# Hybrid encoder block on eight cores: the decay chain laid out with tokens on partitions, its logits' products between those of the first keys, and all first splits on VectorE

### Which function is being tuned?

```python
h = rms_norm(x, norm_mix_w)
z = h @ w_in            # qa, ka, va, qkv_b, a_b, beta_b, gate_b, merge_raw
...
def gated_deltanet(qkv_raw, a_raw, beta_raw, gate_raw, conv_w, a_log, dt_bias, norm_w):
    qkv = jax.nn.silu(causal_short_conv(qkv_raw, conv_w))
    q = l2_normalize(to_chunks(q)) * (B_HEAD_DIM ** -0.5); k = l2_normalize(to_chunks(k)); v = to_chunks(v)
    beta = heads_to_chunks(jax.nn.sigmoid(beta_raw))
    g = heads_to_chunks(-jnp.exp(a_log) * jax.nn.softplus(a_raw + dt_bias))
    o = chunk_gated_delta_rule(q, k, v, g, beta)
...
    # in chunk_gated_delta_rule
    g_cum = jnp.cumsum(g, axis=-1)
    decay = jnp.exp(jnp.where(tri_incl, g_cum[..., :, None] - g_cum[..., None, :], -jnp.inf))
    a_mat = jnp.where(tri_strict, jnp.einsum('bhnid,bhnjd->bhnij', k_beta, k) * decay, 0.0)
    k_dec = k * jnp.exp(g_last[..., None] - g_cum)[..., None]
    q_dec = q * jnp.exp(g_cum)[..., None]
...
x = x + W_out(sigmoid(g_A) * (A @ P_A) + sigmoid(g_B) * (B @ P_B))
x = x + peer_ffn(rms_norm(x, norm_ffn_w), ...)     # gathers 16 experts for each head and token
```

### Which lines change?

The logits are made with tokens on partitions (`ab`: four small products after each of the eight blocks of the first keys), in place of eight products of 16 columns by 512 tokens after the keys. The chain's elementwise steps then run on 128 partitions by 64 elements instead of 16 by 512. The running sum is a product with a triangle of ones (`decay_sums`), the last sum a product with ones, and one transpose (`decay_rows`) gives the rows that go through DRAM. ScalarE copies and exponentiates those rows. GpSimd makes no first split any more: `w_lo` of round 0 and all of `h_lo` are VectorE's. GpSimd scales pair 0's queries before it makes the decay exponents, and ScalarE's exponential of the large decay tile waits for `diff1` alone. The second weight round's DMA is issued in two halves, around the rows' way through DRAM.

```diff
@@ -212,13 +212,19 @@
         osum = sb("osum", [P, 1])
         ovar = sb("ovar", [P, 1])
 
-        rate = sb("rate", [2 * HEADS, 1])
         ROWS = 2 * HEADS
-        scratch = late[0:ROWS, 0].rearrange("p k c -> p (k c)")
-        dx, dax, de, du, dl, resets, inverse, rest = (scratch[:, TOK * n:TOK * n + TOK] for n in range(8))
-        dg = de
-        gc16, gcb_row, dlast = gates[0:ROWS, 0], gates[0:HEADS, 1], dx[0:HEADS]
-        egc_small = sb("egc_small", [HEADS, OWN + NT])
+        scratch = late[:, 0, 3]
+        dx, dax, de, du, dl, inverse, rest, dg = (scratch[:, NT * ROWS * n:NT * ROWS * n + NT * ROWS].rearrange("p (t r) -> p t r", r=ROWS)
+                                                  for n in range(8))
+        decay_consts = scratch[:, 512:672]
+        upto, dt_row, a_log = scratch[:, 512:640], scratch[:, 640:648], scratch[:, 656:672]
+        rate = scratch[:, 672:688]
+        to_turn = scratch[:, 688:728]
+        gcb, gc_last = to_turn[:, 0:NT * HEADS].rearrange("p (t h) -> p t h", h=HEADS), to_turn[:, NT * HEADS:]
+        after_last, beta_log = (scratch[:, 728 + 32 * n:760 + 32 * n].rearrange("p (t h) -> p t h", h=HEADS) for n in (0, 1))
+        turned_rows = late[0:NT * HEADS + HEADS, 0, 3, 800:928]
+        gcb_rows = turned_rows[0:NT * HEADS]
+        gc_own_rows, egc_own_rows = (turned_rows[NT * HEADS:, OWN * n:OWN * n + OWN] for n in (1, 0))
 
         bias = squares[:, 4:8, :]
...
@@ -379,31 +386,31 @@
                     dst, src = to_load[0]
                     sp.dma_start(dst, src).then_inc(ones_in, 16)
...
+            ab_dst, ab_src = to_load[1]
+            sp.dma_start(ab_dst, ab_src).then_inc(ab_in, 16)
             w.load(sp, 0, fresh=True)
-            for dst, src in to_load[1:]:
+            sp.dma_start(decay_consts, decay_dram).then_inc(decay_in, 16)
+            for dst, src in to_load[2:]:
                 sp.dma_start(dst, src).then_inc(consts_in, 16)
...
             for n in (0, 1):
                 small.load(sp, n)
-            w.load(sp, 1)
-            sp.wait_ge(act_decay.sem, act_decay.after("egl"))
-            sp.wait_ge(dve_decay.sem, dve_decay.after("gcb"))
-            sp.dma_start(rows_dram, gcb_row).then_inc(stored, 16)
-            sp.dma_start(own_dram[0:1, 0:HEADS * OWN].rearrange("a (h t) -> (a h) t", t=OWN), gc16[0:HEADS, FROM:TOK]).then_inc(stored, 16)
-            sp.dma_start(own_dram[0:1, HEADS * OWN:2 * HEADS * OWN].rearrange("a (h t) -> (a h) t", t=OWN),
-                         egc_small[:, 0:OWN]).then_inc(stored, 16)
-            sp.dma_start(own_dram[0:1, 2 * HEADS * OWN:].rearrange("a (h t) -> (a h) t", t=NT), egc_small[:, OWN:]).then_inc(stored, 16)
-            sp.wait_ge(stored, 64)
+            w.load(sp, 1, pieces=(0, 1))
+            sp.wait_ge(act_decay.sem, act_decay.after("egc"))
+            sp.dma_start(rows_dram, gcb_rows).then_inc(stored, 16)
+            for n, rows in enumerate((gc_own_rows, egc_own_rows)):
+                sp.dma_start(own_dram[0:1, n * HEADS * OWN:(n + 1) * HEADS * OWN].rearrange("a (h t) -> (a h) t", t=OWN), rows).then_inc(stored, 16)
+            sp.wait_ge(stored, 48)
             rows_of(0)
             sp.dma_start(own_rows[:], own_dram.partition_broadcast(P)).then_inc(rows_in, 16)
+            w.load(sp, 1, pieces=(2, 3))
...
@@ -444,7 +451,14 @@
             def own(name, f):
                 pool.wait_ge(done, pool_front.after(name, f))
 
+            def queries(f):
+                pool.wait_ge(act_front.sem, act_front.after("root_q", f))
+                for x in X:
+                    pool.tensor_tensor(qT[:, x], y_q[:, x], var_q[:, x], ALU.mult).then_inc(pool_q.sem, 1)
+
             def front(f):
+                if f == 0:
+                    queries(f)
                 pool.wait_ge(gc_in, 32 * (f + 1))
                 for x in X:
                     if f:
@@ -461,12 +475,11 @@
                 for x in X:
                     own(f"own{x}", f)
                     pool.tensor_tensor(decay_q[:, x], decay_q[:, x], causal_own, ALU.add).then_inc(done, 1)
-                pool.wait_ge(act_front.sem, act_front.after("root_q", f))
-                for x in X:
-                    pool.tensor_tensor(qT[:, x], y_q[:, x], var_q[:, x], ALU.mult).then_inc(done, 1)
-                for x in X:
-                    own(f"q{x}", f)
-                    pool.tensor_tensor(qdT[:, f % 2, x], qT[:, x], egc_own[:, 2 * f + x], ALU.mult).then_inc(done, 1)
+                if f:
+                    queries(f)
+                for x in X:
+                    pool.wait_ge(pool_q.sem, pool_q.after(f"q{x}", f))
+                    pool.tensor_tensor(qdT[:, f % 2, x], qT[:, x], egc_own[:, 2 * f + x], ALU.mult).then_inc(pool_q.sem, 1)
                 if f == GATES_F + 1:
                     pool.wait_ge(bias_in, 32)
...
@@ -492,16 +505,9 @@
                 for j in range(PAIRS):
                     probs(j)
 
-            for steps in (pool_front, pool_band, pool_asked):
+            for steps in (pool_front, pool_q, pool_band, pool_asked):
                 steps.open(pool)
-            w.lo_first.open(pool)
-            w.low(pool, 0, (0,))
-            for k in BY_POOL:
-                pool.wait_ge(high, k + 1)
-                pool.tensor_tensor(h_lo[:, k, :], h_full[:, k, :], h_hi[:, k, :].bitcast(F32),
-                                   ALU.subtract).then_inc(low["pool"], 1)
-            w.low(pool, 0, range(1, w.n))
-            pool.wait_ge(consts_in, 16 * (len(to_load) - 1))
+            pool.wait_ge(consts_in, 16 * (len(to_load) - 2))
...
@@ -541,10 +547,12 @@
                 for x in X:
                     if x:
                         evacuate("k", x, f, F0, TOK, 0, raw_k[:, x], y_k[:, x])
-                        split(f, x)
+                        if f:
+                            split(f, x)
                     evacuate("q", x, f, F1, BACK + OWN, BACK, raw_q[:, x], y_q[:, x])
-                    if f == 0:
-                        (decays, decay_exps)[x]()
+                if f == 0:
+                    decay_exps()
+                    column_exps()
                 silu("k", 0, f, y_k[:, 0])
                 silu("q", 0, f, y_q[:, 0])
...
@@ -557,6 +565,9 @@
                     act.activation(gate_n[:].rearrange("p j e -> p (j e)"), ps[:, F1, :], ACT.Silu).then_inc(gate_silu, 1)
                 own("silu_q1", f)
                 act.activation(sq_q[:], y_q[:], ACT.Square).then_inc(act_front.sem, 1)
+                if f == 0:
+                    split(0, 0)
+                    split(0, 1)
                 ln_and_exp()
                 evacuate("v", 0, f, F0, TOK, 0, raw_v[:, 0], vT[:, 0])
...
@@ -570,11 +581,10 @@
                 own("ln_q", f)
                 act.activation(var_k[:], var_k[:], ACT.Exp, scale=-0.5).then_inc(act_front.sem, 1)
                 act.activation(var_q[:], var_q[:], ACT.Exp, bias=biases[:, 1:2], scale=-0.5).then_inc(act_front.sem, 1)
-                if f == 0:
-                    column_exps()
                 evacuate("v", 1, f, F0, TOK, 0, raw_v[:, 1], vT[:, 1])
+                act.wait_ge(pool_front.sem, pool_front.after("diff1", f))
+                act.activation(decay[:], decay[:], ACT.Exp)
                 act.wait_ge(pool_front.sem, pool_front.after("masked1", f))
-                act.activation(decay[:], decay[:], ACT.Exp)
                 act.activation(decay_q[:], decay_q[:], ACT.Exp).then_inc(act_front.sem, 1)
                 split(f, 3)
...
@@ -585,28 +595,27 @@
 
             def decays():
                 made = act_decay.sem
-                w.high(act, 0, (2, 3))
                 act.wait_ge(dve_decay.sem, dve_decay.after("neg_abs"))
                 act.activation(de, dax, ACT.Exp).then_inc(made, 1)
                 act.wait_ge(dve_decay.sem, dve_decay.after("e_plus_1"))
                 act.activation(dl, du, ACT.Ln).then_inc(made, 1)
                 act.wait_ge(act_decay.sem, act_decay.after("ln"))
                 act.activation(inverse, dl, ACT.Exp, scale=-1.0).then_inc(made, 1)
-                w.high(act, 1, (0,))
 
             def decay_exps():
                 made = act_decay.sem
-                act.wait_ge(dve_decay.sem, dve_decay.after("gc"))
-                act.activation(egc_small[:, 0:OWN], gc16[0:HEADS, FROM:TOK], ACT.Exp).then_inc(made, 1)
-                act.activation(egc_small[:, OWN:], gc16[0:HEADS, P - 1:TOK:P], ACT.Exp).then_inc(made, 1)
+                act.wait_ge(pe_decay.sem, pe_decay.after("turned"))
+                own = slice(NT * HEADS, NT * HEADS + HEADS)
+                act.copy(gcb_rows, ps[0:NT * HEADS, ROW, P:2 * P]).then_inc(made, 1)
+                act.copy(gc_own_rows, ps[own, ROW, P + OWN:2 * P]).then_inc(made, 1)
+                act.activation(egc_own_rows, ps[own, ROW, P + OWN:2 * P], ACT.Exp).then_inc(made, 1)
 
             def column_exps():
                 made = act_decay.sem
-                act.wait_ge(dve_decay.sem, dve_decay.after("gcol"))
```

(168 more changed lines are left out.)

37 lines of the change are left out of this document (17 added, 20 removed).

### What does the profiler show before the change?

One profiled execution on the slowest core, in us unless ns is written; L12 is line 12 of the kernel. 1 busy time (PEld: TensorE's weight loads), 2 busy tenths in 40 slices (PEclk: granted clock), 3 DMA queues, 4 the chain that ended last, 5 costly groups with the idle time before them and its releaser, 6 DMA issues. The chain is left out here.

```text
span 627.1 us, 8845 instructions; the slowest of 8 cores (615.0 to 627.1 us)
## 1 busy us (share of the span) xinstructions
PE 462.2 (74%) x3320; PEld 288.6 (46%) x3320; DVE 343.3 (55%) x861; ACT 167.4 (27%) x308; POOL 215.3 (34%) x214
## 2 busy tenths in 40 slices
PE   2697999899999999998899887830754444345536
PEld 1354687668876787765676545520210100011101
DVE  3748476468767875753643212485655555564341
ACT  2536542246254425535212131203000100100000
POOL 0431704010404050010100000178788877666800
PEclk9798799999999999999999999985866766666767
DMA  8812984505320631095030497699999999999992
GB/s 232 248 34 74 257 273 158 202 1 180 126 68 2 214 94 64 33 310 196 1 136 1 132 346 233 225 295 324 361 321 321 327 322 331 324 320 317 332 313 78
DMA packets 30842, 127.40 MB, mean 203 GB/s; under 512 B 4408, under 2 KB 5176, under 8 KB 27088
## 3 DMA queue, kind: packets, MB, share of 16 engines
q0 software_dynamic: 18432, 67.12, 32.7%
q1 hardware_dynamic: 12368, 59.72, 29.6%
HBM read 126.54 MB, written 0.28 MB: 202 GB/s over the span
## 5 line engine op out<-in xcount | busy, mean ns | idle before, releaser
L1802 DVE SCALAR_TENSOR_TENSOR pf_product<-query_w,pf_h_rows 128x1024 f32<-128x1024 f32 x57 | 70.0, 1227 | 72.8 <-DMA query_w<-in_down,pf_index 71.0
L1616 PE MATMUL ps<-out_w,pf_spread 128*64 128x512 f32 x160 | 59.1, 882 | 55.9 <-DVE pf_spread L1813 38.4
L1546 POOL DMA_INDIRECT query_w<-in_down,pf_index x57 | 60.6, 1064 | 75.6 <-DVE pf_rest L1765 52.4
L53 PE MATMUL ps<-h_lo,w_hi 128*128 128x512 f32 x160 | 72.2, 451 | 10.5 <-issue 4.3
L55 PE MATMUL ps<-h_hi,w_hi 128*128 128x512 f32 x160 | 64.1, 401 | 0.0
L54 PE MATMUL ps<-h_hi,w_lo 128*128 128x512 f32 x160 | 64.1, 401 | 0.0
L1616 PE MATMUL ps<-pf_up_rest,pf_spread 128*64 128x512 f32 x96 | 35.5, 875 | 34.8 <-DVE pf_spread L1813 25.6
L1616 PEld LDWEIGHTS ps<-out_w,pf_spread 128*64 128x64 f32 x160 | 14.3, 193 | 99.7 <-DVE pf_spread L1813 44.9
L1551 POOL DMA_INDIRECT out_w<-in_up,pf_index x40 | 46.9, 1174 | 12.3 <-issue 11.9
L453 POOL TENSOR_SCALAR late<-late,mb_gcol 128x128 f32<-128x128 f32 x32 | 23.4, 747 | 73.9 <-DMA late<-rows_dram 73.9
L53 PEld LDWEIGHTS ps<-h_lo,w_hi 128*128 128x128 f32 x160 | 30.9, 193 | 27.7 <-issue 16.1
(11 more groups left out here) (279 smaller groups left out, 916.5 us busy)
## 6 DMA issues: line engine op xcount, KB each, us to landing
late<-in_w_small SPq DMA_DIRECT2D x18, 1024.0 KB, 7.8
late<-in_w_kv SPq DMA_DIRECT2D x24, 512.0 KB, 8.5
late<-in_w_proj SPq DMA_DIRECT2D x3, 2048.0 KB, 12.6
out_w<-in_w_out SPq DMA_DIRECT2D x2, 2048.0 KB, 13.8
query_w<-in_w_query SPq DMA_DIRECT2D x2, 2048.0 KB, 25.5
late<-in_w_query SPq DMA_DIRECT2D x2, 2048.0 KB, 18.1
mb_x<-in_xT SPq DMA_DIRECT2D x4, 512.0 KB, 10.0
late<-rows_dram SPq DMA_DIRECT2D x8, 256.0 KB, 5.8
```

The source lines that it names most:

```text
L53: pe.matmul(out, w_hi, x_lo, start=first, stop=False)
L1546: pool.indirect_dma_start(down_slot(n), None, down_dram, rows(n)).then_inc(down_in[n % DOWN_RING], 16)
L1616: ins = pe.matmul(ps[halves[half], bank, part], x, weights[:, columns[half]][:, part], start=first, stop=last)
L1802: dve.scalar_tensor_tensor(out=product[:, n % 2, :], in0=down_slot(n), scalar=1.0, in1=h_rows[:], op0=ALU.mult, op1=ALU.mult, accum_out=do ...
```

### How fast was the old version?

| | |
|---|---|
| median of 3 runs | 628.28 us (625.58 to 628.33) |
| the profiled execution | 628.9 us, span of its slowest core 627.1 us (cores 615.0 to 627.1 us) |
| busy share of the span, core 0 | TensorE 74%, VectorE 55%, GpSimd 34%, ScalarE 27% |
| TensorE busy in 0 to 20, 20 to 30, 30 to 40, 40 to 50 us | 7.44, 6.57, 9.68, 9.19 us |
| TensorE busy in 50 to 60, 60 to 70, 70 to 80, 80 to 90 us | 7.67, 7.65, 10.00, 9.59 us |
| VectorE busy in 20 to 30, 30 to 40, 40 to 50, 50 to 60 us | 9.78, 4.60, 6.77, 7.49 us |
| granted TensorE clock in 20 to 30, 50 to 60, 60 to 70, 70 to 80 us | 0.66, 0.96, 0.53, 1.00 |
| DMA busy share in 30 to 60, 60 to 70, 70 to 80 us | 0.18, 0.68, 1.03 |
| TensorE busy in 130 to 200 and 200 to 340 us | 68.06 of 70, 131.83 of 140 us |
| 400 to 627 us | TensorE 106.83, VectorE 121.54, GpSimd 147.13 us busy, DMA busy share 0.91 |

### What happened to the run time?

The kernel now needs 2.6% more time.

The kernel became slower: 644.86 us median (642.77 to 646.24) against 628.28 us, ratio 1.0265 with a 95% interval of 1.023 to 1.030, so about 16.6 us lost where 7 us were forecast as gained. The profiled execution took 644.28 us, and its slowest core, core 2, has a span of 642.4 us (cores 629.1 to 642.4; before 615.0 to 627.1). All times are of runs in the faster of two states; runs in which the cores showed a lower clock, such as one of the kernel before at 672.31 us, are left out.

The account below looks back on a forecast made before the run. Pair 0's front, with nothing to hide behind, was taken as the bound: 10 to 12 us earlier to the roots, about 5 given back by GpSimd, net 6 to 7 us, so 621.5 us, range 616 to 627.

Parts of the forecast that it names:

- first premise: Front of pair 0: a wait there is paid in full; later TensorE, busy 97% (130 to 200 us), neither wins nor loses it.
- The logits' products hide between the first keys' blocks; second keys 5 to 6 us earlier.: TensorE, first keys: most of the products' 7.04 us hidden while it waits for VectorE's splits; second keys 5 to 6 us earlier.
- The decay chain leaves the gap of 7.4 us ahead of the second keys' taps.: VectorE, between second keys' evacuation (50.0 us) and taps (57.4): most of 7.4 us goes, with 64 elements instead of 512.
- the 10 to 12 us forecast up to the roots: Front of pair 0: sum of the gains up to the roots, which were to come 10 to 12 us earlier.
- GpSimd's new order gives about 5 us back.: GpSimd, pair 0: queries scaled before the differences, about 11 us from roots to decays, losing 5 of the 11 gained.
- The split of `h_lo` on VectorE costs under 1 us.: VectorE, first keys: splitting all eight blocks there costs under 1 us more.
- The strongest rival named: ScalarE's moved splits and serial GpSimd eat the gain, or TensorE's clock falls in a new gap: about 629 us; no separate chance.

### Why was the prediction wrong?

The prediction was 621.5 us (616 to 627), a gain of 7 us, for a kernel that took 644.86 us, 16.6 us more than before. Its main omission, a term that it put at nothing by not naming it: the change also laid the decay rows out in DRAM as 32 rows of 128 tokens, so that each broadcast to 128 partitions moves 512 B runs where it moved 2 KB. **This is the main cause of the measured loss.** The kernel before with this part alone took 647.15 us against 628.12 (ratio 1.0293, 1.0218 to 1.0368), and the changed kernel with this part alone undone took 634.68 us instead of 644.86. The median landing of a 256 KB broadcast went from 5.8 to 9.8 us, and back to 5.9 us when this part was undone. On the way it held up the loads behind: ScalarE waited 12.3 us for a weight piece, and with that piece moved ahead TensorE waited 11.5 us for the next load (641.47 us). The prediction read the diff for engines' work and never costed a transfer.

Its first premise, that a wait in the front of pair 0 is paid in full and later neither won back nor lost, held for this kernel: in medians over the eight cores the first product with the decays came 14.6 us later than before, and the same place of pair 3, some 190 us on, 14.7 us later.

Point by point:

- **"The logits' products hide between the first keys' blocks; second keys 5 to 6 us earlier."** Wrong in sign: the second keys started at 47.77 us instead of 40.77 (9.1 us later in medians over the cores). There was no idle time to hide 7.04 us in: over the 9.9 us of the first keys' products TensorE had been busy for 9.15 us before. And the products took 13.8 us. The granted clock was 0.50 (1.2 GHz) from 20 to 50 us, with TensorE busy for all of 30 to 50 us, where it was 1.00 from 30 us before, so the first keys' own products slowed as well. At the full clock the new form costs no more than the old one: its 64 passes start 0.21 us apart at 0.50, and where they ran at 1.00 they started 0.11 us apart, which makes 7.1 us for all 64 (an estimate). But between the keys the clock stayed at half, and within a single block of these passes it fell to half too. With the products put in one block behind the first keys, the second keys started at 42.92 us and the kernel took 637.11 us, 7.7 us less than the changed kernel's 644.86. This is the second cause. The Trainium skill, TensorE: Matmul & The Clock Gate, section "What's actually happening", says that the array's clock has a half and a full level and follows how busy TensorE has lately been. The two levels agree with this trace (a product of 512 columns starts 0.43 us after the one before it, or 0.23 us). But TensorE was busy for 10.00 of 10 us and stayed at 0.50, so the busy share in the profile alone does not tell the level, and the measurement decides.
- **"The decay chain leaves the gap of 7.4 us ahead of the second keys' taps."** Right as far as the taps: they started 0.03 us after the evacuation. But from the second keys' evacuation to the sums of the first keys' squares only 4.6 us of it arrived (7.6 us where it was 12.2 us, on every core), because ScalarE, as its rows in the trace show, now copies the decay rows ahead of the keys' silu. With the logits' products in one block behind the first keys and the 2 KB runs back, these sums came at 58.2 us in the median over the cores, against 58.6 us before: the 10 to 12 us forecast up to the roots were not there in any kernel.
- **"GpSimd's new order gives about 5 us back."** Right in mechanism, too large: from the roots to the first product with the decays 9.3 us (83.70 to 93.01) against 6.5 before, 2.8 us lost. The two short steps of GpSimd that the sum took from the trace before at 1.80 and 1.58 us took 0.86 and 0.59 us here, and the eight differences 5.83 us where 6.39 had been put in. No run undid this order alone.
- **"The split of `h_lo` on VectorE costs under 1 us."** Held: from the first scaling of the input to the last `h_lo` it took 10.5 us (18.2 to 28.7), before 11.7 us (20.2 to 31.9); TensorE was busy for 9.53 of 10 us from 20 to 30 us, so it hardly waited for it.
- **Not in the sum at all: the weight loads moved behind the broadcasts.** With the 2 KB runs back, ScalarE still waited 7.9 us for a piece that the kernel before had never waited for. With both causes undone it waited 7.0 us, the roots came 3.7 us later than before in medians over the cores, and the kernel took 630.18 us, ratio 1.0041 (1.0003 to 1.0079). So no part of the forecast gain reached the end even then. What the late order costs by itself is read from these waits; no run put it back with both causes undone.
- **The strongest rival named** was ScalarE's splits, GpSimd's order, or the clock in a new gap, at 629 us. The clock was indeed a cause, but in a stretch with no gap, and the broadcasts were missing; the kernel was 16 us slower than even this rival.

The parts do not add exactly: undone alone the two causes give 10.2 and 7.7 us, together 14.7 of 16.6. In the kernel before the 512 B runs cost 19 us, more than in the changed kernel; the traces place 9.5 us of it (median over the cores) before the first product with the decays of pair 0, 5.0 more between there and pair 1, and 3.9 between pairs 1 and 2. What stays open is why the broadcasts are slower: the runs are shorter, four times as many, and 4 KB apart, all eight cores make such reads, and no run separated these. The Trainium skill, DMA: Bandwidth & Descriptors, section "Why small descriptors are slow (HBM only)", names a fixed overhead for each packet. The direction agrees with this trace (256 KB in 9.8 us against 5.8); whether that overhead is the reason no run here shows.

### What carries over to other kernels?

When a diff turns a layout around, follow the tensor to every transfer that reads it and compare the length of the contiguous runs, above all in a broadcast, which repeats them for every partition; then look at what is queued behind it and who waits for that. Work that is to be hidden needs idle time to hide in: read it from the profile before (0.75 of 9.9 us here). Price a matmul at the clock that it will be granted: many products of 16 columns between the full ones went with half the clock for both kinds here, so read the granted clock beside the busy share. A load moved back in the queue has to be counted as a term of its own, even when no engine's work changes. And compare two kernels over all their cores: here the slowest core of one started 2 to 3 us behind its others.

### What did the runs show of the hardware?

- A broadcast of 256 KB to 128 partitions, made by all eight cores, landed in 4.3 to 6.2 us in runs of 2 KB (each core's median, three kernels) and in 6.7 to 11.2 us in runs of 512 B (five kernels). A transfer of 512 or 528 KB queued behind it landed in 7.1 to 10.2 us beside the long runs and in 10.7 to 17.9 us beside the short ones.
- TensorE was granted 0.50 of its clock for 30 us while it was busy for 29.5 of them: three products of 512 columns alternated with eight passes of 16 columns. With the short passes in one block behind the full ones the clock was 0.84 from 20 to 30 us, fell to 0.50 within the block with TensorE busy throughout, and rose again at about 47 us among full products.
- fp32 passes of 16 columns with a weight load of 128 columns each started 0.11 us apart at a granted 1.00 and 0.21 us apart at 0.50. 64 of them took 13.8 us between the keys and 10.1 us in one block; 16 passes of 512 columns for the same logits took 7.0 us at 1.00.
